# Head norms of a two-part network on one core: the mean of squares from a rounded part and a rest, instead of one single-precision product

## The chip, the cores and the metric

The kernel runs on one core of a Trainium2 chip, as one program for the whole network. The metric is the device time of one execution in microseconds (us), lower is better; three runs of the kernel before had a median of 3151.2 us (3149.58 to 3152.61).

## What is computed

The reference is a network of two parts with two layers each, on 512 tokens of width 1024. All of it is in single precision (f32). The change touches one place of the second part: in differential attention, the query and key of each of 4 heads are two vectors of 64 elements per token, and each of those is divided by its root mean square:

```python
q = rmsnorm(da_q.reshape(B, S, DA_HEADS, 2, DA_QK_DIM), da_q_norm_g[l]) * (DA_QK_DIM ** -0.5)
k = rmsnorm(da_k.reshape(B, S, DA_HEADS, 2, DA_QK_DIM), da_k_norm_g[l])
v = da_v.reshape(B, S, DA_HEADS, DA_V_DIM)
o_da = diff_attention(q, k, v, lam, bias_dist)
```

`DA_QK_DIM` is 64 and there are two layers, so there are 8 such tiles of 128 channels by 512 tokens (q and k of 4 heads) in each of two layers: 16 in all.

## The kernel before

Everything is held transposed: channels on the 128 partitions, tokens (512) in the free dimension. A weight matrix comes in units of 128 x 1024 through a ring of DMA buffers. Single-precision products are made of three products in the format `float32r`, a rounded form of f32 (fp32r in the rows): ACT copies a unit into its rounded part `w_hi` (line 313, `split_hi`), DVE subtracts that from the unit to get the rest `w_lo` (line 321, `split_lo`), the activations are split in the same way, and TensorE (PE) adds up hi x hi, lo x hi and hi x lo in one PSUM bank (lines 340 to 342, `product`). A projection of one output tile is 8 input tiles by 3 products, 24 matmuls.

Each engine has its own instruction stream, in an order that is fixed when the program is built. `behind(proj, followers)` writes that order: for each tick t of the projection it puts the work of tick t of the projection, and behind it the ticks of the followers that are due by then. Engines wait for each other by semaphores alone; an engine whose next instruction waits does nothing else meanwhile.

The stage of the second part that matters here projects 26 tiles. Of the first twelve, tiles 0, 3, 6, 9 are the queries of heads 0 to 3, tiles 1, 4, 7, 10 the keys, the others the values. DVE takes each out of PSUM (line 666, which also multiplies by the factor of the layer's norm and raises the semaphore `copied`). `head_norms` works behind this in ticks n = 0 to 8. I call what belongs to one tile a step, steps 0 to 7. Step n belongs to projected tile 3 * (n // 2) + n % 2, and its tick stands behind the projection's tick 3 * (n // 2) + n % 2 + 1. So on PE its mean product stands behind the product of the *following* tile. In a step:

- ACT squares the tile (line 1874), PE multiplies the squares by a constant 128 x 128 matrix of ones or 1/64 in two blocks (line 1884, bank 3), which spreads the sum over the partitions;
- one tick later ACT takes logarithm and exponential (lines 1867, 1869) for the inverse root, and DVE multiplies the tile by it (lines 1902, 1905), raising `normed`.

GpSimd (POOL) adds the causal mask to four bias tiles in tick 0 (line 1862), after a wait for the bias that a DMA loads, and has no more work in the twelve tiles. The follower `diff`, the attention, starts behind the projection's tick 5; its products stand on PE between projections and behind mean products. The follower `conv` has POOL products later (line 2072, then 2077). In layer 0 of the second part the first two projected tiles are made together (`two_products`, lines 358 to 362), between mean products of the norm ahead (line 988), so that PE has nothing between them and step 0's mean product.

Of the kernel before, what the change touches and what calls it, by code (L numbers as in the profile page):

```python
# [28 lines left out]
F32 = mybir.dt.float32  # L29
F32R = mybir.dt.float32r  # L30
BF16 = mybir.dt.bfloat16
ACT = mybir.ActivationFunctionType
ALU = mybir.AluOpType
AX_X = mybir.AxisListType.X

P = 128
# [13 lines left out]
SLOT = 2 * UNIT  # L50
RING = 3
AHEAD = 3
SEMS = (72, 58)
TILES = 63
NEG = -1.0e30
LAM_INIT = [0.8 - 0.6 * float(np.exp(-0.3 * l)) for l in range(DEPTH)]
# [152 lines left out]
class Core:  # L209


    def __init__(self, nc, ctx, wts):
# [24 lines left out]
        self.mask_loaded, self.rows_loaded, self.halved = sem("mask_loaded"), sem("rows_loaded"), sem("halved")  # L237
        self.pools = [[sem(f"stage{p}_{i}") for i in range(SEMS[p])] for p in range(2)]
        self.past, self.cleared, self.entered = sem("past"), sem("cleared"), sem("entered")
# [43 lines left out]
    def sem(self):  # L283
        self.next_sem += 1
        return self.pools[self.stage % 2][self.next_sem - 1]
# [1559 lines left out]

def head_norms(k, l, copied, loaded, lam_v, lam_p, sq, bank):

    squared, mean_done, logged, inverse, masked, normed, lam_sum, lam_exp, chain = (k.sem() for _ in range(9))
    src = [k.tile(4 * (n % 2) + n // 2) for n in range(8)]
    lam = k.small[:, 40:44]

    def gpsimd(pool, n):
        if n == 0:
            pool.wait_ge(loaded, 80)
            for h in range(4):  # L1860
                own = k.tile(30 + h)[:, T - P:T]
                pool.tensor_tensor(own, own, k.mask[:, T - P:T], ALU.add).then_inc(masked, 1)

    def scalar(act, n):
        if n >= 1:
            act.wait_ge(mean_done, n)
            act.activation(sq[(n - 1) % 2], k.bank(bank), ACT.Ln, bias=k.eps(64e-6 if n % 2 else 1e-6)).then_inc(logged, 1)
            act.wait_ge(logged, n)
            act.activation(sq[(n - 1) % 2], sq[(n - 1) % 2], ACT.Exp, scale=-0.5).then_inc(inverse, 1)
        if n < 8:  # L1870
            act.wait_ge(copied, 3 * (n // 2) + n % 2 + 1)
            if n >= 2:
                act.wait_ge(normed, n - 1)
            act.activation(sq[n % 2], src[n], ACT.Square).then_inc(squared, 1)
        if n == 1:
            act.wait_ge(lam_sum, 2)
            act.activation(lam[:, 0:2], lam[:, 0:2], ACT.Exp).then_inc(lam_exp, 1)

    def tensor(pe, n):
        if n < 8:  # L1880
            pe.wait_ge(squared, n + 1)
            if n >= 1:
                pe.wait_ge(logged, n)
            pe.matmul(k.bank(bank), k.c("mean64" if n % 2 else "sum64"), sq[n % 2], start=True, stop=True).then_inc(mean_done, 1)  # L1884

    chains = []

    def vector(dve, n):
        if n == 0:
            chains.append(Chain(dve, chain))  # L1890
            ch = chains[0]
            dve.wait_ge(loaded, 80)
            lp = lam_v.rearrange("p (a b c) -> p a b c", a=2, b=2)
            ch.then(dve.tensor_tensor(lam_p.rearrange("p (a c) -> p a c", a=2), lp[:, :, 0, :], lp[:, :, 1, :], ALU.mult))
            dve.reduce_sum(lam[:, 0:1], lam_p[:, 0:64], AX_X).then_inc(lam_sum, 1)
            dve.reduce_sum(lam[:, 1:2], lam_p[:, 64:128], AX_X).then_inc(lam_sum, 1)
        ch = chains[0]
        if n >= 1:
            m, rs = n - 1, sq[(n - 1) % 2]
            dve.wait_ge(inverse, n)  # L1900
            if m % 2 == 0:
                dve.scalar_tensor_tensor(out=src[m], in0=src[m], scalar=k.v("da_q_g", l), in1=rs,
                                         op0=ALU.mult, op1=ALU.mult).then_inc(normed, 1)
            else:
                dve.scalar_tensor_tensor(out=src[m], in0=src[m], scalar=k.v("da_k_g", l), in1=rs,
                                         op0=ALU.mult, op1=ALU.mult).then_inc(normed, 1)
        if n == 2:

            dve.wait_ge(lam_exp, 1)
            ch.then(dve.tensor_tensor(lam[:, 2:3], lam[:, 1:2], lam[:, 0:1], ALU.subtract))  # L1910
            ch.then(dve.tensor_scalar(lam[:, 3:4], lam[:, 2:3], -LAM_INIT[l], None, ALU.add))

    w = Work(9, tensor, scalar, vector, gpsimd)
    w.normed, w.masked, w.nlam = normed, masked, lam[:, 3:4]
    return w
# [264 lines left out]
def program(nc, wts, x_in, const_in, mask_in, vec_in, onehot_in, relb_in, lora_in, lam_in, out, bias_rows_dram, bias_dram):  # L2180
    with ExitStack() as ctx:
# [29 lines left out]
        for l in range(DEPTH):  # L2211
            n, act, up = second_block(k, l, n, hidden if l == 0 else act, up, const_in, lam_in, bias_dram, out)
# [10 lines left out]
def mlp_down(k, n, hidden, up, half, stats=None):  # L2223
    down = project_residual(k, n, None, hidden, ALPHA if half == 0 else 1.0, units=2, rhs_ready=up.out_lo,
                            stats=stats,
                            free=lambda pe, t: pe.wait_ge(up.relu_done, MLP_HALF - 7 + t))
    return down, n + 2 * DT
# [158 lines left out]
def ffn_down(k, l, n, act, up, half):  # L2386
    def up_left(pe, t):
        last = max(f for f in range(FFN_HALF) if f % 4 == t // 2)
        pe.wait_ge(up.finished, last + 1)

    down = project_residual(k, n, None, act, 1.0, units=2, rhs_ready=up.out_lo, free=up_left,
                            squares=bool(half and l + 1 < DEPTH), acc=k.tile(0), sq=[k.tile(2), k.tile(3)])
    return down, n + 2 * DT


def second_block(k, l, n, act, up, const_in, lam_in, bias_dram, out):
# [4 lines left out]
    if l == 0:  # L2401
        moments = Moments(k, k.tile(2), k.tile(0), tiles(35, 37), DT)
        last, n = mlp_down(k, n, act, up, 1, moments)
    else:
        last, n = ffn_down(k, l - 1, n, act, up, 1)
    begun = n
    bias_loaded, constants_loaded = k.sem(), k.sem()
    lam_v, lam_p = k.tile(39)[:, 0:256], k.tile(39)[:, 256:384]
# [22 lines left out]
    else:  # L2431
# [5 lines left out]
        bank_free = lambda pe, t: pe.wait_ge(last.added, 7 + t) if t < 2 else None  # L2437
    proj = project(k, n, None, h, place, turned=[12 + t for t, c in enumerate(MIX_ORDER) if c < 16], cos="cos2", sin="sin2", rows=P,
                   rhs_ready=norm.out_lo, factor=rstd, between=between, bank_free=bank_free, two=norm.out_hi if l == 0 else None)
    heads = head_norms(k, l, proj.copied, bias_loaded, lam_v, lam_p, [k.tile(37), k.tile(38)], 3)  # L2440

    def constants_ready(eng):
        if l == 0:
# [72 lines left out]
    def y_ready(act, i):  # L2516
        if i == 0:
# [5 lines left out]
                         sq=tiles(0, 2), early=2)  # L2523
# [5 lines left out]
    h, act = k.halves(28, DT), k.halves(5, FFN_HALF)  # L2529
# [12 lines left out]
    down, n = ffn_down(k, l, n, act, up, 0)  # L2542
# [7 lines left out]
    final, n = ffn_down(k, l, n, act, up, 1)  # L2550
# [108 lines left out]
```

## Time and profile before

| | us |
|---|---|
| median of three runs | 3151.2 |
| the profiled execution's own time | 3148.18 |
| its span, first to last instruction | 3146.4 |
| PE busy | 3064.1 (97%) |
| DVE busy | 1710.3 (54%) |
| ACT busy | 1145.2 (36%) |
| POOL busy | 178.7 (6%) |

The span is the time from the first to the last instruction on the core; 1.8 us lie around it. Matmuls are pipelined, and their recorded durations overlap: how fast PE works is read from the starts of successive matmuls, not from the duration of one. A product of two f32 operands is recorded as two matmuls. The granted clock of PE over the whole execution is 0.989 of full speed.

### The profile page before, as it was taken

Reading aid. Unit: us, or ns where it says so; the run is one execution under the profiler, and the core shown is the slowest. Engines: PE = TensorE matmul, PEld = TensorE weight load, DVE = VectorE, ACT = ScalarE, POOL = GpSimd, SP = SyncE. Lnnn points to the kernel's source line nnn. Section 1 sums busy time; section 2 is a strip of 40 time slices with the busy share of each in tenths; the row PEclk is TensorE's granted clock in tenths of the full one; section 3 lists DMA queues with packets and bytes.
Section 4 is the critical chain, followed back from the end, with each engine's and each line's share of the span. In section 5 each row is a group of like instructions: output and inputs, shape, how many; then the busy total and the mean of one; then the engine's idle time right before and its main releaser. Section 6 shows DMA issues by size and latency. Waiting matters only on the chain.

```text
span 3146.4 us, 40453 instructions
## 1 busy us (share of the span) xinstructions
PE 3064.1 (97%) x16496; PEld 2417.0 (77%) x16496; DVE 1710.3 (54%) x2702; ACT 1145.2 (36%) x1827; POOL 178.7 (6%) x129
## 2 busy tenths in 40 slices
PE   8988899999999899999999999999999999999999
PEld 6777678887777678887677788788877768878887
DVE  3766553344777764243457555654644754556463
ACT  4443242233444443132443423332334442343232
POOL 1211100001000020001000001000010000000000
PEclk9999999999999999999999999999999999999999
DMA  4210022222122112222212122223232212222322
GB/s 173 80 55 20 28 81 96 94 94 101 68 69 74 59 62 99 94 94 94 103 67 81 67 94 94 92 78 105 80 125 73 69 66 94 95 93 85 110 84 77
DMA packets 41556, 264.77 MB, mean 84 GB/s; under 512 B 4600, under 2 KB 4984, under 8 KB 13980
## 3 DMA queue, kind: packets, MB, share of 16 engines
q1 hardware_dynamic: 41364, 262.18, 24.4%
q8 instruction: 131, 2.15, 0.3%
q14 instruction: 53, 0.43, 0.0%
q10 hardware_dynamic: 8, 0.01, 0.0%
HBM read 260.07 MB, written 3.42 MB: 84 GB/s over the span
## 4 chain that ended last, share of the span: by engine, by line
PE 81%; DVE 5%; ACT 2%; issue 1%; DVEq 0%; ACTq 0%
PE psum L340 24%; PE psum L342 24%; PE psum L341 24%; PE psum L1047 1%; DVE tiles L1111 1%; PE psum L2124 1%; PE psum L2125 1%; PE psum L2126 1%; PE psum L1056 1%; ACT tiles L1087 1%; PE psum L1038 1%; DVE w_lo L321 1%; PE psum L695 1%; PE psum L1884 0%; PE psum L362 0%
## 5 line engine op out<-in xcount | busy, mean ns | idle before, releaser
L340 PE MATMUL psum<-hi,w_hi 128*128 128x512 f32 x3608 | 1444.9, 400 | 16.8 <-DVE lo L592 8.7
L342 PE MATMUL psum<-hi,w_lo 128*128 128x512 f32 x3608 | 1425.9, 395 | 0.0
L341 PE MATMUL psum<-lo,w_hi 128*128 128x512 f32 x3608 | 1425.8, 395 | 0.0
L313 ACT ACTIVATE w_hi<-ring 128x1024 fp32r<-128x1024 f32 (+1 forms) x495 | 505.3, 1021 | 899.4 <-PE psum L342 835.1
L321 DVE TENSOR_TENSOR w_lo<-ring,w_hi 128x1024 fp32r<-128x1024 f32 (+1 forms) x495 | 592.9, 1199 | 429.1 <-ACT w_hi L313 429.0
L340 PEld LDWEIGHTS psum<-hi,w_hi 128*128 128x128 f32 x3608 | 677.4, 188 | 188.5 <-DVE lo L592 9.3
L341 PEld LDWEIGHTS psum<-lo,w_hi 128*128 128x128 f32 x3608 | 677.5, 188 | 167.4 <-issue 6.7
L342 PEld LDWEIGHTS psum<-hi,w_lo 128*128 128x128 f32 x3608 | 676.8, 188 | 165.7
L784 DVE SCALAR_TENSOR_TENSOR xT<-xT,psum 128x512 f32<-128x512 f32 x96 | 65.9, 686 | 208.7 <-PE psum L342 208.7
L1087 ACT ACTIVATE tiles<-tiles,small 128x256 f32<-128x256 f32 (+3 forms) x176 | 94.9, 540 | 152.7 <-DVE small L1111 152.4
L1778 DVE TENSOR_TENSOR tiles<-tiles 128x512 f32<-128x512 f32 x64 | 44.3, 693 | 169.9 <-ACT tiles L1770 169.9
L1770 ACT ACTIVATE tiles<-psum 128x512 f32<-128x512 f32 x64 | 38.2, 598 | 212.0 <-PE psum L342 209.2
L1074 ACT ACTIVATE tiles<-psum 128x128 f32<-128x128 f32 (+1 forms) x80 | 35.0, 438 | 186.8 <-PE psum L1038 186.8
L2154 DVE TENSOR_TENSOR psum<-psum,tiles 128x512 f32<-128x512 f32 x48 | 33.6, 699 | 116.1 <-PE psum L342 116.0
L1047 PE MATMUL psum<-tiles 128*128 128x256 f32 (+7 forms) x352 | 89.8, 439 | 0.0
L1111 DVE CUSTOM_DVE_ANT_0 tiles<-psum,tiles 128x128 f32<-128x128 f32 (+3 forms) x96 | 44.1, 484 | 68.7 <-PE psum L1047 68.7
L800 POOL TENSOR_TENSOR tiles<-tiles 128x512 f32<-128x512 f32 x18 | 29.9, 1664 | 830.6 <-ACT tiles L759 830.6
L1056 PEld LDWEIGHTS psum<-tiles 128*128 128x128 f32 x400 | 53.9, 193 | 21.8 <-ACT tiles L1074 17.5
L1816 ACT ACTIVATE hi<-tiles 128x512 fp32r<-128x512 f32 x44 | 27.8, 632 | 113.0 <-DVE tiles L1837 113.0
L1809 ACT ACTIVATE tiles<-psum,vec 128x512 f32<-128x512 f32 x44 | 34.3, 779 | 95.2 <-DVE psum L1822 95.2
L829 POOL TENSOR_TENSOR tiles<-xT 128x512 f32<-128x512 f32 x4 | 7.0, 1751 | 1025.4 <-DVE xT L784 1025.4
L1056 PE MATMUL psum<-tiles 128*128 128x128 f32 x400 | 61.6, 285 | 2.5 <-ACT tiles L1078 2.5
(265 smaller groups left out, 2542.8 us busy)
## 6 DMA issues: line engine op xcount, KB each, us to landing
ring<-in_weights SPq DMA_DIRECT2D x211, 1024.0 KB, 4.8
ring<-in_weights SPq DMA_DIRECT2D x28, 704.0 KB, 4.0
ring<-in_weights SPq DMA_DIRECT2D x4, 896.0 KB, 4.5
ring<-in_weights SPq DMA_DIRECT2D x3, 832.0 KB, 4.4
xT<-in_x SPq DMA_DIRECT2D x8, 256.0 KB, 6.3
tiles<-bias_repeated SPq DMA_DIRECT2D x8, 256.0 KB, 6.7
out<-xT SPq DMA_DIRECT2D x8, 256.0 KB, 2.8
held<-in_const SPq DMA_DIRECT2D x1, 1344.0 KB, 7.9
```

Of the source, the lines that this page charges most:

```text
L313: act.activation(self.w_hi[:, n % AHEAD, 0:UNITS[n] * P], self.raw(n), ACT.Copy).then_inc(self.hi_ready, 1)
L321: dve.tensor_tensor(self.w_lo[:, n % AHEAD, w], self.raw(n), self.w_hi[:, n % AHEAD, w].bitcast(F32), ALU.subtract).then_inc(self.lo_ready, 1)
L340: pe.matmul(out, hi, rhs.hi(first + at), start=(at == 0), stop=False)
L341: pe.matmul(out, hi, rhs.lo(first + at), start=False, stop=False)
L342: last = pe.matmul(out, lo, rhs.hi(first + at), start=False, stop=(at == end))
L784: dve.scalar_tensor_tensor(out=k.x(t), in0=k.x(t), scalar=scale, in1=k.bank(t % nb), op0=ALU.mult, op1=ALU.add).then_inc(added, 1)
L1047: pe.matmul(s_bank[g][:, lo:hi], q[:, i * P:(i + 1) * P], key[:, lo:hi], start=True, stop=True).then_inc(scores_done, 1)
L1056: last = pe.matmul(o_bank[:, i * P:(i + 1) * P], heads[h][1][:, b], probT[u % 2][:, b], start=(j == 0), stop=(j == i))
L1087: act.activation(prob[g][:, lo:hi], prob[g][:, lo:hi], ACT.Exp, bias=s[:, top:top + 1], scale=-1.0, accum_out=s[:, 3 + g:4 + g]).then_inc( ...
L1111: dve.tensor_tensor_reduce(out=prob[g][:, span], in0=s_bank[g][:, span], in1=bias[:, end - ((i + 1) * P - first(i)):end], scale=-scale, sc ...
L1770: act.activation(buf[t % 2], k.bank(t % 8), ACT.Relu).then_inc(relu_done, 1)
L1778: dve.tensor_tensor(buf[t % 2], buf[t % 2], buf[t % 2], ALU.mult).then_inc(squared, 1)
```

## The change

The squares are split like all other operands of a projection. ACT writes the square straight into the rounded format (`hi`); POOL squares the same tile in full precision into the old f32 tile (`sq`), then subtracts the rounded square from it and rounds the result (`lo`); PE makes two products, ones x hi and ones x lo, with the matrix of ones copied once per layer into the rounded format by ACT (`ones`). A new semaphore `rest` counts POOL's instructions. ACT's square no longer waits for `normed` of two steps earlier but for the mean product of two steps earlier; that wait for `normed` moves to POOL's square.

```diff
-def head_norms(k, l, copied, loaded, lam_v, lam_p, sq, bank):
+def head_norms(k, l, copied, loaded, lam_v, lam_p, sq, hi, lo, ones, bank):
...
-    squared, mean_done, logged, inverse, masked, normed, lam_sum, lam_exp, chain = (k.sem() for _ in range(9))
+    squared, mean_done, logged, inverse, masked, normed, lam_sum, lam_exp, chain, rest = (k.sem() for _ in range(10))
...
                 pool.tensor_tensor(own, own, k.mask[:, T - P:T], ALU.add).then_inc(masked, 1)
+        if n < 8:
+            pool.wait_ge(copied, 3 * (n // 2) + n % 2 + 1)
+            if n >= 2:
+                pool.wait_ge(normed, n - 1)
+            pool.tensor_tensor(sq[n % 2], src[n], src[n], ALU.mult).then_inc(rest, 1)
+            pool.wait_ge(rest, 2 * n + 1)
+            pool.wait_ge(squared, n + 3)
+            pool.tensor_tensor(lo[n % 2], sq[n % 2], hi[n % 2].bitcast(F32), ALU.subtract).then_inc(rest, 1)
 
     def scalar(act, n):
+        if n == 0:
+            act.activation(ones[:, 0:P], k.c("sum64"), ACT.Copy).then_inc(squared, 1)
+            act.activation(ones[:, P:2 * P], k.c("mean64"), ACT.Copy).then_inc(squared, 1)
...
             if n >= 2:
-                act.wait_ge(normed, n - 1)
-            act.activation(sq[n % 2], src[n], ACT.Square).then_inc(squared, 1)
+                act.wait_ge(mean_done, n - 1)
+            act.activation(hi[n % 2], src[n], ACT.Square).then_inc(squared, 1)
...
     def tensor(pe, n):
         if n < 8:
-            pe.wait_ge(squared, n + 1)
+            pe.wait_ge(squared, n + 3)
             if n >= 1:
                 pe.wait_ge(logged, n)
-            pe.matmul(k.bank(bank), k.c("mean64" if n % 2 else "sum64"), sq[n % 2], start=True, stop=True).then_inc(mean_done, 1)
+            mean = ones[:, n % 2 * P:(n % 2 + 1) * P]
+            pe.matmul(k.bank(bank), mean, hi[n % 2], start=True, stop=False)
+            pe.wait_ge(rest, 2 * n + 2)
+            pe.matmul(k.bank(bank), mean, lo[n % 2], start=False, stop=True).then_inc(mean_done, 1)
```

Three places of the streams show what moves. The first is POOL in the stage of layer 0, from the mask sums of tick 0 on (`stage1_9` is the bias load, `stage1_30` is `copied`, 33 `squared`, 38 `normed`, 42 `rest`, 55 and 56 a semaphore of `conv`):

```order
 L1862 TENSOR_TENSOR tiles<-tiles,mask 128x128 [waits stage1_9]
 L1862 TENSOR_TENSOR tiles<-tiles,mask 128x128 x3
-L2072 TENSOR_TENSOR tiles<-tiles 128x512 [waits stage1_30] x2
-L2077 TENSOR_TENSOR tiles<-tiles 128x512 [waits stage1_55,stage1_30] x2
+L1867 TENSOR_TENSOR tiles<-tiles 128x512 [waits stage1_30]
+L1870 TENSOR_TENSOR lo_4537<-tiles,hi_4534 128x512 [waits stage1_33,stage1_42]
+L1867 TENSOR_TENSOR tiles<-tiles 128x512 [waits stage1_30]
+L1870 TENSOR_TENSOR lo_4537<-tiles,hi_4534 128x512 [waits stage1_33,stage1_42]
+L1867 TENSOR_TENSOR tiles<-tiles 128x512 [waits stage1_38,stage1_30]
```

Where POOL went from the mask sums to the products of `conv`, it now has eight pairs, a square (line 1867 of the changed kernel) and a subtraction (line 1870), and only then `conv`'s products.

The second is PE in layer 0 around step 0, before and then of the change (`stage1_33` is `squared`, `stage1_42` is `rest`):

```order
L362 MATMUL psum<-lo_4532,w_hi 128x512
L988 MATMUL psum<-tiles,common 128x512 [waits stage1_22]
L1884 MATMUL psum<-tiles,common 128x512 [waits stage1_33]
L340 MATMUL psum<-hi_4531,w_hi 128x512 [waits lo_ready]
L341 MATMUL psum<-lo_4532,w_hi 128x512
```

```order
L362 MATMUL psum<-lo_4533,w_hi 128x512
L988 MATMUL psum<-tiles,common 128x512 [waits stage1_22]
L1896 MATMUL psum<-hi_4534,lo_4539 128x512 [waits stage1_33]
L1898 MATMUL psum<-lo_4537,lo_4539 128x512 [waits stage1_42]
L340 MATMUL psum<-hi_4532,w_hi 128x512 [waits lo_ready]
```

The one mean product has become two (lines 1896 and 1898, on the tile of ones, here called `lo_4539`), the second with a wait for POOL, and the next projection stands behind that wait.

The third is ACT in layer 0 at step 0, before and then of the change (`stage1_30` is `copied`, `stage1_34` is `mean_done`):

```order
L313 ACTIVATE w_hi<-ring 128x1024 [waits unit_used,slot_filled0]
L1874 ACTIVATE tiles<-tiles 128x512 [waits stage1_30]
L313 ACTIVATE w_hi<-ring 128x1024 [waits unit_used,slot_filled0]
L1867 ACTIVATE tiles<-psum,common 128x512 [waits stage1_34]
L1869 ACTIVATE tiles<-tiles 128x512 [waits stage1_35]
```

```order
L313 ACTIVATE w_hi<-ring 128x1024 [waits unit_used,slot_filled0]
L1874 ACTIVATE lo_4539<-common 128x128
L1875 ACTIVATE lo_4539<-common 128x128
L1885 ACTIVATE hi_4534<-tiles 128x512 [waits stage1_30]
L313 ACTIVATE w_hi<-ring 128x1024 [waits unit_used,slot_filled0]
L1878 ACTIVATE tiles<-psum,common 128x512 [waits stage1_34]
```

The two copies of the matrices stand ahead of the first square; the rest of ACT's order is the same.

## Rows read from the trace of the kernel before

**Rows 1.** The page, part 4: the chain that ended last, by engine.

```profile
PE 81%; DVE 5%; ACT 2%; issue 1%; DVEq 0%; ACTq 0%
```

**Rows 2.** Timeline of PE, layer 0: start us, us, engine, line, operands.

```profile
1558.51 0.40 PE L342 MATMUL psum<-hi,w_lo 128*128 128x512 f32 x1
1558.74 1.02 PE L1884 MATMUL psum<-tiles,common 128*128 128x512 f32 x2
...
1559.83 0.39 PE L341 MATMUL psum<-lo,w_hi 128*128 128x512 f32 x1
...
1570.55 0.40 PE L342 MATMUL psum<-hi,w_lo 128*128 128x512 f32 x1
```

**Rows 3.** POOL sums of two tiles, one line: ns min/median/max.

```profile
L834 POOL TENSOR_TENSOR tiles<-tiles x24: 1282/1305/2362, 384.4 to 1510.6; 128x512 f32<-128x512 f32 x24
```

**Rows 4.** Timeline: a POOL product of `conv` behind its tile's copy.

```profile
1648.56 0.69 DVE L666 TENSOR_TENSOR tiles<-psum,tiles 128x512 f32<-128x512 f32 x1
1649.16 1.22 DVE L321 TENSOR_TENSOR w_lo<-ring,w_hi 128x1024 fp32r<-128x1024 f32 x1
1649.32 2.19 POOL L2072 TENSOR_TENSOR tiles<-tiles 128x512 f32<-128x512 f32 x1 [111.55 <-DVE tiles L666]
```

**Rows 5.** Timeline of PE and DVE at step 0, layer 0.

```profile
1550.69 0.69 DVE L666 TENSOR_TENSOR tiles<-psum,tiles 128x512 f32<-128x512 f32 x1 [6.03 <-ACT tiles L966]
1551.64 1.23 DVE L321 TENSOR_TENSOR w_lo<-ring,w_hi 128x1024 fp32r<-128x1024 f32 x1 [0.26 <-ACT w_hi L313]
1552.18 1.13 PE L1884 MATMUL psum<-tiles,common 128*128 128x512 f32 x2 [2.90 <-ACT tiles L1874]
...
1553.96 1.22 DVE L321 TENSOR_TENSOR w_lo<-ring,w_hi 128x1024 fp32r<-128x1024 f32 x1
```

**Rows 6.** Timeline of POOL, PE and DVE at step 0, layer 1.

```profile
2353.05 1.81 POOL L1862 TENSOR_TENSOR tiles<-tiles,mask 128x128 f32<-128x128 f32 x4 [15.16 <-DMA tiles<-bias_repeated]
...
2354.12 1.02 PE L1884 MATMUL psum<-tiles,common 128*128 128x512 f32 x2
...
2355.47 1.22 DVE L321 TENSOR_TENSOR w_lo<-ring,w_hi 128x1024 fp32r<-128x1024 f32 x1 [0.46 <-ACT w_hi L313]
```

**Rows 7.** Timeline of DVE and PE at step 5, layer 0.

```profile
1594.91 0.69 DVE L666 TENSOR_TENSOR tiles<-psum,tiles 128x512 f32<-128x512 f32 x1
1595.51 1.22 DVE L321 TENSOR_TENSOR w_lo<-ring,w_hi 128x1024 fp32r<-128x1024 f32 x1
1596.64 0.75 DVE L1902 SCALAR_TENSOR_TENSOR tiles<-tiles,vec 128x512 f32<-128x512 f32 x1
...
1597.70 1.02 PE L1884 MATMUL psum<-tiles,common 128*128 128x512 f32 x2
```

**Rows 8.** Timeline, layer 0: copy and mean product of steps 4, 6 and 7.

```profile
1584.90 0.69 DVE L666 TENSOR_TENSOR tiles<-psum,tiles 128x512 f32<-128x512 f32 x1 [2.11 <-PE psum L342]
...
1590.30 1.02 PE L1884 MATMUL psum<-tiles,common 128*128 128x512 f32 x2
...
1611.13 0.68 DVE L666 TENSOR_TENSOR tiles<-psum,tiles 128x512 f32<-128x512 f32 x1
...
1613.26 1.02 PE L1884 MATMUL psum<-tiles,common 128*128 128x512 f32 x2
...
1617.47 0.69 DVE L666 TENSOR_TENSOR tiles<-psum,tiles 128x512 f32<-128x512 f32 x1
...
1621.87 1.02 PE L1884 MATMUL psum<-tiles,common 128*128 128x512 f32 x2
```

**Rows 9.** Stretches: us; busy of PE, PEld, DVE, ACT, POOL; granted clock, DMA, GB/s.

```profile
188.80:192.30 3.50, 0.00 (x0) 0.00 (x0) 1.26 (x2) 1.50 (x2) 0.00 (x0) 0.96 0.00 0
192.40:195.40 3.00, 3.00 (x22) 2.34 (x24) 0.00 (x0) 0.60 (x1) 0.00 (x0) 0.50 0.95 314
361.20:366.40 5.20, 0.00 (x0) 0.00 (x0) 4.75 (x8) 2.78 (x4) 0.00 (x0) 0.97 0.00 0
1549.40:1552.10 2.70, 0.00 (x0) 0.00 (x0) 1.15 (x2) 2.67 (x5) 0.00 (x0) 1.00 0.00 0
```

More of the change, by code:

```diff
@@ L52 @@
 AHEAD = 3
-SEMS = (72, 58)
+SEMS = (72, 59)
 TILES = 63
@@ L2439, in second_block @@
                    rhs_ready=norm.out_lo, factor=rstd, between=between, bank_free=bank_free, two=norm.out_hi if l == 0 else None)
-    heads = head_norms(k, l, proj.copied, bias_loaded, lam_v, lam_p, [k.tile(37), k.tile(38)], 3)
+    heads = head_norms(k, l, proj.copied, bias_loaded, lam_v, lam_p, [k.tile(37), k.tile(38)], *([parts(0), parts(1)] for parts in (k.halves(26, 2).hi, k.halves(26, 2).lo)),
+                       k.halves(42, 1).lo(0), 3)
     def constants_ready(eng):
```

## The prediction

> **What bounds the kernel now.** I read the page's chain first: PE holds 81% of what ended last [rows 1], so a microsecond taken from PE's stream is a microsecond of the kernel, and so is one in which PE waits. Then the timeline of PE around the mean products. Matmul durations overlap, so starts count: the second matmul of a projection starts at 1559.83 and the 48th at 1570.55 (two projections of 24, with nothing between) [rows 2], 10.72 us for 46 steps, a pitch of 0.233 us. Across a mean product, two such matmuls (L342, then L340) and the pair L1884 between them lie from 1558.51 to 1559.83 [rows 2]: 1.32 us, less two steps of 0.233, leaves 0.85 us for one single-precision mean product. Of the 16 mean products PE waited for only one, 2.90 us in layer 0, step 0 [rows 5].
>
> Then the timelines of DVE and POOL in the same stretch: when is a tile copied out of PSUM, and when does PE reach its mean product? That gap is all that the new POOL pair gets.
>
> **What the change removes.** Each mean product goes from 0.85 us to two products of 0.233 us, 0.47. That gives 0.39 us, for 16 of them 6.2 us, if PE never waits.
>
> **What it adds on PE: a wait for POOL.** Behind the waiting second product stands PE's whole stream, so a late POOL is paid in full. POOL needs, from the end of the copy, a square and a subtraction.
>
> *One POOL operation.* The profile has POOL operations of the same size: 1.28 us at best, 1.30 in the median, 2.36 at worst [rows 3]. What makes the difference can be seen in a product that starts 0.07 us behind its tile's copy, the very place of the new square: it takes 2.19 us [rows 4]. Beside it ran DVE's w_lo of 1.22 us, with 1.06 us of overlap. So 1.06 us beside an instruction with two SBUF inputs cost 0.89 us, 0.84 for each microsecond. The copy itself reads PSUM and one tile. I take 1.30 us plus 0.84 of every overlap with w_lo or the norm's multiplication (0.75 us, two SBUF tiles). The nearest bounds are 1.28 (no hold at all) and 2.36 (always the worst row). That POOL squares, or rounds its result to fp32r, no row shows; I take it as free, since DVE's rounding w_lo runs at the rate of its other operations (1.22 us for 1024 columns against 0.69 for 512) [rows 4].
>
> A note in the Trainium skill, "Advanced Engine Details and Errata", VectorE Performance Modes, says that POOL is disturbed by Vector instructions in a two-port mode, and its table has no such mode for a two-tensor instruction; by it w_lo would leave POOL alone and the sum would be that of the second rival below. The same skill's "GPSIMD Engine Reference", Key points, adds Vector instructions with two SBUF inputs, and the 2.19 us beside w_lo agrees with that page.
>
> *Steps 5, 6 and 7.* The copy is followed at once by w_lo and then by the norm's multiplication [rows 7]. Square: 2.19 + 0.84 x 0.75 = 2.82; subtraction 1.30; three handovers of 0.07: 4.33 us from the copy's end to the second product, and 0.23 us until PE is free.
> - Step 5: copied at 1595.60, so PE free at 1600.16. Now it is free at 1597.70 + 0.85 = 1598.55 [rows 7]: 1.6 us lost.
> - Step 6: copied at 1611.81, free at 1616.37, now 1614.11 [rows 8]: 2.3 us lost.
> - Step 7: copied at 1618.16, free at 1622.72, now 1622.72 [rows 8]: nothing either way.
>
> *Steps 1 to 4.* Step 4 is the tightest with 4.71 us from copy (1585.59) to PE's arrival (1590.30) [rows 8]; 4.33 fits. Steps 1 and 2 have about as much, step 3 more. Four times 0.39: 1.55 us won.
>
> *Step 0, layer 0.* PE already waits here. Copied at 1551.38; the square starts at 1551.45, wholly beside the first w_lo (1.23 us [rows 5], hold 1.03): ends 1553.78. The subtraction from 1553.85 lies beside the second w_lo (1553.96, 1.22 us): ends 1556.17. PE free at 1556.47, now 1552.18 + 0.85 = 1553.03 [rows 5]: 3.4 us lost. ACT's two copies of the matrix stand ahead of its square here, but the rounded square is needed only when POOL's own is done, 2.3 us after the copy, so they are covered; without that cover they would cost their own length, under half a microsecond (an estimate: each has a quarter of a square's columns).
>
> *Step 0, layer 1.* POOL's queue decides. Its mask sums wait for the bias and end at 2354.86, behind PE's arrival at 2354.12 [rows 6]. Square from 2354.86, beside w_lo (2355.47, 1.22 us): ends 2357.18; subtraction, with DVE now waiting for the norm, 2358.55; PE free at 2358.85, now 2354.97: 3.9 us lost.
>
> Layer 1's steps 1 to 7 have the gaps of layer 0 (within 0.05 us). So: layer 0, 3.4 - 1.55 + 1.6 + 2.3 = 5.75; layer 1, 3.9 - 1.55 + 1.6 + 2.3 = 6.25; together 12.0 us lost.
>
> **The clock.** After PE had been idle for some 3.2 us the granted clock fell to its lower level (1.2 GHz, 0.50) in one place, and only after 4.9 in another (0.96 of 3.50 us, 0.97 of 5.20); it stayed there for about 3 us of work; 2.7 us of idling at step 0 in layer 0 did not lower it [rows 9]. Afterwards PE would idle there for some 3 us, make one product, and idle for 3.5 more: I take a fall, half of 3 us of work lost, 1.5. In layer 1 the idle time is 4.3 us, between the two cases: half of that, 0.8. The waits of steps 5 and 6 (some 2 and 2.6 us) are below the case without a fall.
>
> **Sum.** 12.0 + 2.3 = 14.3 us on top of 3148.2, the profiled execution's own time (span 3146.4 and 1.8 around it), 3162.5. The median of the runs is 3.0 us above that execution, so 3165.5.
>
> Nothing else is paid: the longer POOL stream ends before `conv`'s first product in its tick 15, ACT's wait for the mean product instead of `normed` ends sooner, and what the attention does behind a late mean product moves with PE.
>
> **Rivals.**
> 1. *The rests come in time everywhere.* Then only the gain is left: 3151.2 - 6.2 = 3145. It needs a pair of POOL operations within about 2.1 us of the copy at steps 5 and 6 (gaps 2.10 and 1.45 [rows 7, 8]), under 1.1 us each, when the fastest of 24 was 1.28 [rows 3]; and at step 0 of layer 1 even that would not do, since the mask sums come first. It is the case on the other side, and decides when POOL's time per operation falls under 0.7 us.
> 2. *POOL is not held up by DVE.* 1.28 us each, 2.77 from copy to second product: step 5 +0, step 6 +0.7, step 7 -0.39, steps 1 to 4 -1.55, so -1.2 a layer; step 0 +1.35 and +2.8. Together +1.7 without a fall of the clock: 3153. Against it stands the 2.19 us [rows 4].
> 3. *POOL is slower than assumed* (rounding, or DVE in its way throughout): 2.36 us each, 4.93 from the copy: steps 5 to 7 +2.2, +2.9, +0.6, steps 1 to 4 still -1.55, step 0 +3.5 and +5.0: 16.8, with 3.0 for two falls of the clock 19.8: 3171. Here step 4 is just in time (4.93 against 4.71 + 0.23), and any more makes steps 1, 2 and 4 late too.
> 4. *The products don't get shorter*, if PE takes the new pair in two passes each like the f32 product: the 6.2 us of gain are missing from the forecast, 3172. The rows of the same formats in `product` are single ones with a pitch of 0.233 [rows 2], so I give this little.
>
> **How the numbers follow.** This kernel's measurement can tell about 0.2%, 6.3 us, from no change. The forecast (POOL late at steps 0, 5 and 6) 0.70, most of it between 3158 and 3170; rival 1 0.03; rival 2 0.10; rival 3 0.13; rival 4 0.04. Faster is rival 1: 0.03. Same is rival 2 and a little of the forecast: 0.12. Slower 0.85. The range goes from rival 2, just left out at its lowest, to a little above rivals 3 and 4: 3154 to 3173.
>
> **What would show it.** In the profile after: mean products as single matmuls with successors 0.23 us behind; POOL with 32 more operations of about 1.3 to 2.9 us, the squares longer than the subtractions; PE idle before the second mean product at steps 0, 5 and 6 of either layer (some 3.5, 2 and 2.6 us) with POOL's subtraction as the releaser, and none at steps 1 to 4; the granted clock at 0.50 behind step 0. The prediction is wrong if POOL's squares beside w_lo take 1.3 us, if POOL's pair takes over 5 us (then steps 1, 2 and 4 wait as well), or if the clock falls behind each of the waits.

## The result, and the profile after

The changed kernel takes 3167.73 us in the median of 6 runs (3163.89 to 3170.06), the kernel before 3149.94 in 6 runs (three of them those of the table above): a ratio of 1.0055 [1.0045, 1.0065]. The profiled execution of after took 3169.69 us, with a span of 3167.9.

The page of after, its chain by engine; it answers to [rows 1].

```profile
PE 79%; DVE 5%; ACT 2%; issue 2%; POOL 1%; DVEq 0%; ACTq 0%; POOLq 0%
```

POOL, absent from the chain of before, now holds 1% of it: its own instructions are part of what PE waited for. The waits of PE, of after (us in total, times, longest):

```profile
PE psum L1898 <- POOL lo L1870: 11.5, 6, 3.5
...
PE psum L1896 <- ACT hi L1885: 3.3, 1, 3.3
```

L1896 is the product of the rounded squares, L1898 that of the rest. Of 16 rests 6 come late, steps 0, 5 and 6 of either layer. Where they are in time, the pair is as short as hoped. Timeline of PE in after, step 7, layer 0:

```profile
1632.07 0.39 PE L1896 MATMUL psum<-hi,lo 128*128 128x512 f32 x1
1632.30 0.40 PE L1898 MATMUL psum<-lo,lo 128*128 128x512 f32 x1
1632.53 0.39 PE L340 MATMUL psum<-hi,w_hi 128*128 128x512 f32 x1
```

Both products have successors 0.23 us behind them, 0.46 us where [rows 2] gave 0.85.

POOL's two new lines in after, all 16 of each (ns min/median/max):

```profile
L1867 POOL TENSOR_TENSOR tiles<-tiles x16: 1038/1042/1954, 1555.3 to 2439.2; 128x512 f32<-128x512 f32 x16
L1870 POOL TENSOR_TENSOR lo<-tiles,hi x16: 1287/1654/2122, 1556.5 to 2442.0; 128x512 fp32r<-128x512 f32 x16
```

The square, whose two operands are one tile, is cheaper than every sum of two tiles in [rows 3]: 1.04 us against 1.28. That it multiplies instead of adding is not the reason, since POOL's products of two different tiles take as long as the sums; one line of them, of before:

```profile
L1336 POOL TENSOR_TENSOR tiles<-tiles x4: 1287/1294/1307, 102.8 to 173.3; 128x512 f32<-128x512 f32 x4
```

Timeline of DVE, POOL and PE in after, step 5 of layer 0; it answers to [rows 7]:

```profile
1600.60 0.68 DVE L666 TENSOR_TENSOR tiles<-psum,tiles 128x512 f32<-128x512 f32 x1
1601.20 1.22 DVE L321 TENSOR_TENSOR w_lo<-ring,w_hi 128x1024 fp32r<-128x1024 f32 x1
1601.36 1.95 POOL L1867 TENSOR_TENSOR tiles<-tiles 128x512 f32<-128x512 f32 x1 [5.67 <-DVE tiles L666]
1602.33 1.53 DVE L1916 SCALAR_TENSOR_TENSOR tiles<-tiles,vec 128x512 f32<-128x512 f32 x1
...
1603.38 0.39 PE L1896 MATMUL psum<-hi,lo 128*128 128x512 f32 x1
1603.39 1.59 POOL L1870 TENSOR_TENSOR lo<-tiles,hi 128x512 fp32r<-128x512 f32 x1
...
1605.03 0.50 PE L1898 MATMUL psum<-lo,lo 128*128 128x512 f32 x1 [1.27 <-POOL lo L1870]
...
1605.37 0.38 PE L1038 MATMUL psum<-common,tiles 128*128 128x128 f32 x2
```

The square begins behind w_lo and is held up by it (1.95 us, not 1.04); then the norm begins behind the square and is held up in its turn (1.53 us, where [rows 7] had 0.75). From the copy's end (1601.28) to the second product are 3.75 us. PE spends 1605.37 - 1603.38 = 1.99 us on the step, 1.14 more than 0.85. Step 6 has the same pattern, with PE 2.64 us on it and 1.79 lost:

```profile
1618.72 1.95 POOL L1867 TENSOR_TENSOR tiles<-tiles 128x512 f32<-128x512 f32 x1 [13.74 <-DVE tiles L666]
...
1620.09 0.39 PE L1896 MATMUL psum<-hi,lo 128*128 128x512 f32 x1
1620.75 1.59 POOL L1870 TENSOR_TENSOR lo<-tiles,hi 128x512 fp32r<-128x512 f32 x1
...
1622.39 0.50 PE L1898 MATMUL psum<-lo,lo 128*128 128x512 f32 x1 [1.91 <-POOL lo L1870]
...
1622.73 0.49 PE L1038 MATMUL psum<-common,tiles 128*128 128x128 f32 x3
```

Step 0 of layer 0, timeline of after (PE, POOL and DVE); it answers to [rows 5]:

```profile
1555.29 1.04 POOL L1867 TENSOR_TENSOR tiles<-tiles 128x512 f32<-128x512 f32 x1 [13.02 <-DVE tiles L666]
1555.47 1.95 DVE L321 TENSOR_TENSOR w_lo<-ring,w_hi 128x1024 fp32r<-128x1024 f32 x1 [0.26 <-ACT w_hi L313]
1556.41 0.49 PE L1896 MATMUL psum<-hi,lo 128*128 128x512 f32 x1 [3.30 <-ACT hi L1885]
1556.50 2.04 POOL L1870 TENSOR_TENSOR lo<-tiles,hi 128x512 fp32r<-128x512 f32 x1 [0.16 <-ACT hi L1885]
...
1558.59 0.79 PE L1898 MATMUL psum<-lo,lo 128*128 128x512 f32 x1 [1.69 <-POOL lo L1870]
1559.18 0.63 PE L340 MATMUL psum<-hi,w_hi 128*128 128x512 f32 x1
```

Here the square is first and w_lo waits (1.95 us for 1.22); the subtraction then waits for w_lo. Step 0 of layer 1, timeline of POOL and PE; it answers to [rows 6]:

```profile
2365.64 1.82 POOL L1862 TENSOR_TENSOR tiles<-tiles,mask 128x128 f32<-128x128 f32 x4 [15.03 <-DMA tiles<-bias_repeated]
2366.83 0.40 PE L1896 MATMUL psum<-hi,lo 128*128 128x512 f32 x1
2367.41 1.04 POOL L1867 TENSOR_TENSOR tiles<-tiles 128x512 f32<-128x512 f32 x1
2368.53 2.12 POOL L1870 TENSOR_TENSOR lo<-tiles,hi 128x512 fp32r<-128x512 f32 x1
...
2370.71 0.69 PE L1898 MATMUL psum<-lo,lo 128*128 128x512 f32 x1 [3.48 <-POOL lo L1870]
2371.20 0.63 PE L340 MATMUL psum<-hi,w_hi 128*128 128x512 f32 x1
```

Stretches of after behind steps 0 and 6 of layer 0, then of layer 1 (columns as in [rows 9]):

```profile
1558.00:1562.00 4.00, 3.41 (x8) 2.74 (x9) 3.95 (x6) 1.94 (x4) 2.72 (x3) 0.57 0.18 25
...
1623.00:1627.00 4.00, 4.00 (x21) 3.47 (x19) 2.00 (x9) 1.98 (x7) 0.00 (x0) 0.57 0.22 92
...
2371.00:2375.00 4.00, 4.00 (x12) 3.12 (x12) 0.75 (x1) 1.94 (x4) 1.94 (x2) 0.59 0.57 231
2436.00:2440.00 4.00, 4.00 (x18) 3.68 (x17) 2.04 (x9) 2.50 (x8) 0.83 (x1) 0.61 0.01 4
```

Four times the granted clock stands near its lower level (1.2 GHz, 0.50) behind a wait; I call such a stretch a fall. Before had 1.00 behind step 0 of layer 0 [rows 9].

**Where the time went.** I measure the part of each layer that the change touches from the start of the last product of the input norm's mean (L988 in layer 0, L718 in layer 1) to the first eight-fold product of the next stage. The two ends in layer 0, timeline of PE in before:

```profile
1548.25 1.02 PE L988 MATMUL psum<-tiles,common 128*128 128x512 f32 x2
...
1724.46 1.04 PE L2007 MATMUL psum<-common,tiles 128*128 128x128 f32 x8
```

In layer 0 this goes from 1548.25 to 1724.46 before (176.21 us), from 1552.08 to 1734.27 after (182.19); in layer 1 181.43 before and 188.90 after. So the change costs 6.0 + 7.5 = 13.5 us there. The other 8.0 of the 21.5 us between the two profiled executions lie where both kernels run the same code: 3.8 ahead of it, 2.9 between the layers, 1.3 behind it.

### The profile page after: what moved, and what is told of

The parts are those of the page before. It is cut to its first block, busy times and chain, and to the rows that moved or that the text cites. A ratio compares the mean times of both kernels' runs of the same rounds, so it can differ in the third digit from the quotient of the medians.

```text
span 3167.9 us, 40522 instructions
## 1 busy us (share of the span) xinstructions
PE 3071.5 (97%) x16496; PEld 2426.3 (77%) x16496; DVE 1721.4 (54%) x2702; ACT 1146.2 (36%) x1831; POOL 225.6 (7%) x161
## 4 chain that ended last, share of the span: by engine, by line
PE 79%; DVE 5%; ACT 2%; issue 2%; POOL 1%; DVEq 0%; ACTq 0%; POOLq 0%
PE psum L340 23%; PE psum L341 23%; PE psum L342 23%; PE psum L1047 1%; DVE tiles L1111 1%; ACT tiles L1087 1%; PE psum L2139 1%; PE psum L2140 1%; PE psum L2138 1%; PE psum L1056 1%; PE psum L1038 1%; DVE w_lo L321 1%; PE psum L358 1%; PE psum L695 1%; PE psum L362 1%
```

## The experiments

Again, late, before_late and norest ran on one chip (before 3149.79 us, 26 runs), the last four on another (before 3150.99, 30 runs), so medians of the two groups are compared through the before of each. "Part" is the stretch just defined, from each profile, for layers 0 and 1.

| kernel | us, median (range) | ratio to before | part 0 | part 1 |
|---|---|---|---|---|
| before (first profile) | 3149.94 (3148.33 to 3152.61) | | 176.21 | 181.43 |
| after (first profile) | 3167.73 (3163.89 to 3170.06) | 1.0055 [1.0045, 1.0065] | 182.19 | 188.90 |
| again | 3162.26 (3160.71 to 3165.2) | 1.0036 [1.0024, 1.0049] | 181.91 | 188.68 |
| late | 3142.77 (3141.53 to 3146.54) | 0.9977 [0.9967, 0.9986] | 170.63 | 178.89 |
| before_late | 3147.28 (3145.0 to 3150.67) | 0.9991 [0.9982, 1.0] | 173.02 | 181.44 |
| norest | 3147.52 (3143.95 to 3151.94) | 0.9992 [0.9983, 1.0001] | 175.00 | 178.27 |
| mask_after | 3156.63 (3155.08 to 3162.25) | 1.0016 [1.0007, 1.0025] | 181.94 | 182.01 |
| late56 | 3156.17 (3154.5 to 3160.65) | 1.0014 [1.0005, 1.0023] | 177.13 | 185.21 |
| poolbeside | 3146.8 (3144.76 to 3153.43) | 0.9987 [0.9978, 0.9996] | 173.46 | 178.31 |
| late_norest | 3142.86 (3138.52 to 3146.36) | 0.9972 [0.9961, 0.9982] | 169.85 | 178.28 |

**again**: the changed kernel, unaltered.

> The changed kernel once more, unaltered, to see what of its profile comes back. Theory: PE waits for POOL's rest at steps 0, 5 and 6 of both layers (1.7 and 3.5 us, 1.3, 1.9 in the first profile), the same to 0.1 us each time, and each of them can be followed by a lower clock; the runs spread over some 5 us because it differs from execution to execution where the clock falls in the rest of the program. So 3163 to 3170 us, and the falls behind steps 0 and 6 come back in most executions. Rival: the falls of the clock behind steps 0 and 6 were chance of that one execution, like those of other stages; then they stand elsewhere in this profile, and the waits alone are left as the steady part of the loss.

12.5 us above before this time, not 17.8. PE's waits are the same to 0.1 us, both parts the same to 0.3, and the clock falls behind steps 0 and 6 of both layers once more; the stretch of again behind step 6 of layer 0:

```profile
1620.00:1624.00 4.00, 4.00 (x21) 3.45 (x20) 1.70 (x9) 1.68 (x6) 0.00 (x0) 0.57 0.27 113
```

The low stretches of the first profile between the parts and behind them are not there: the parts are 620.36 us apart here, 623.31 in the first profile of after and 620.40 in that of before. So 13 us come back with the change. What the first profile had on top lies in unchanged code, where falls differ between executions. For the other runs only the mean clock is on record, and it agrees: 0.984 in the three runs of 3169 to 3170 us, 0.986 or 0.987 in the other eight of the two sets (3160.71 to 3165.86).

**late**: every step of the head norms one tick later.

```
-    ... [(heads, lambda u: 3 * (u // 2) + u % 2 + 1), ...
+    ... [(heads, lambda u: 3 * (u // 2) + u % 2 + 2), ...
```

> All of the change, but every step of the head norms stands one tick later behind the projection (one more projected tile, 5.6 us of PE, between the copy and the mean product). The work on each engine is the same; only the waits go. Theory: PE finds each rest done, the loss is gone and the gain of 16 x 0.39 = 6.2 us is left, with 1 to 3 us more from the wait that the kernel before had at step 0 of layer 0: 3141 to 3145 us. Rival 1, that POOL's new work slows DVE and ACT and that this is what costs: the loss stays, above 3160 us. Rival 2, that the two products are no cheaper than the one: about 3150 us.

Faster than both kernels. PE's waits in the profile of late:

```profile
PE psum L1898 <- POOL lo L1870: 0.3, 2, 0.2
```

The 11.5 us are down to 0.3, and the 3.3 us for ACT at step 0 of layer 0 are gone as well, though POOL and DVE still hold each other up: squares take up to 2.03 us, norms up to 1.8. Only the subtractions got shorter, with a median of 1.30 us instead of 1.65. Timeline of late, step 0, layer 0:

```profile
1552.87 1.04 POOL L1867 TENSOR_TENSOR tiles<-tiles 128x512 f32<-128x512 f32 x1 [13.85 <-DVE tiles L666]
1553.05 1.94 DVE L321 TENSOR_TENSOR w_lo<-ring,w_hi 128x1024 fp32r<-128x1024 f32 x1 [0.26 <-ACT w_hi L313]
...
1555.02 1.30 POOL L1870 TENSOR_TENSOR lo<-tiles,hi 128x512 fp32r<-128x512 f32 x1 [1.11 <-ACT hi L1885]
...
1556.09 0.39 PE L1896 MATMUL psum<-hi,lo 128*128 128x512 f32 x1
...
1556.37 0.51 PE L1898 MATMUL psum<-lo,lo 128*128 128x512 f32 x1
```

w_lo is held up just as in after; but a whole projection of PE's work now covers it.

**before_late**: the same delay in the kernel before.

> The kernel before with the same one tick of delay for its head norms, as a control for the run with the changed kernel delayed. Theory: its mean products waited only once (2.9 us, step 0 of layer 0), and the projection that would then come first waits for its own w_lo until 0.7 us after the old mean product began, so at most 1 us is won: 3149 to 3150 us. Rival: the later place itself is worth several us (the wait at step 0, a fall of the clock); then this run gains 3 us or more and the delayed change owes that much to the place, not to the products.

Part 0 is 3.2 us shorter, part 1 the same: the wait of 2.90 us at step 0 of layer 0 [rows 5] is gone, with nothing waiting in its place. I had expected w_lo to hold PE there; it didn't. So the rival's 3 us came, not my 1: the delay alone is worth 3.2 us (2.5 by the medians); the rest of what late gains is the change's.

**norest**: no work on POOL, the second product takes the rounded squares again.

```
-        if n < 8:
-            pool.wait_ge(copied, 3 * (n // 2) + n % 2 + 1)
...
-            pe.wait_ge(rest, 2 * n + 2)
-            pe.matmul(k.bank(bank), mean, lo[n % 2], start=False, stop=True).then_inc(mean_done, 1)
+            pe.matmul(k.bank(bank), mean, hi[n % 2], start=False, stop=True).then_inc(mean_done, 1)
```

> The changed kernel without POOL's squares and subtractions: the second product takes the rounded squares again in place of the rest, so the norms come out wrong by a factor, and PE makes the same two products with no wait for POOL. Theory: the gain alone, 6.2 us, less some 0.4 us for the copies of the matrix ahead of the square in layer 0: 3143 to 3145 us, with no fall of the clock behind steps 0 and 6. Rival: the two products cost as much as the one, or the waits weren't the loss: 3150 us or more.

Without the rests the loss is gone, but the time is 2.5 us above the top of what I expected. Of these 1.5 show in part 0: at step 0 of layer 0 PE waits 3.30 us for ACT's square (2.90 before: the two copies of the matrix stand ahead of it), and the clock falls, which I had not expected. The other 1.0 is not in the parts; part 1 is 3.16 us shorter than before, 8 x 0.395.

**mask_after**: POOL's mask sums of step 0 stand behind its square and subtraction.

```
     def gpsimd(pool, n):
-        if n == 0:
-            pool.wait_ge(loaded, 80)
...
         if n < 8:
...
+        if n == 0:
+            pool.wait_ge(loaded, 80)
...
```

> POOL's four mask sums stand behind its pair of step 0 instead of ahead of it. Theory (in step 0 of layer 1 it is the mask sums that make POOL's pair late, and PE's wait with the fall of the granted clock behind it is paid in full): that wait of 3.5 us shrinks to about 1 us or less, no fall of the clock behind it, layer 1's stretch 4 to 5.5 us shorter than in the changed kernel (188.7 to about 184), whole 3157 to 3159 us; layer 0 as in the changed kernel. Rival (POOL's square and subtraction are late by themselves, beside w_lo): PE still waits 2 to 3 us there and the time stays at 3160 to 3163.

Timeline of mask_after, step 0, layer 1 (L1862 and L1865 are the square and the subtraction here, L1870 the mask sums):

```profile
2359.87 1.04 POOL L1862 TENSOR_TENSOR tiles<-tiles 128x512 f32<-128x512 f32 x1 [11.67 <-DVE tiles L666]
2361.21 1.93 POOL L1865 TENSOR_TENSOR lo<-tiles,hi 128x512 fp32r<-128x512 f32 x1 [0.30 <-ACT hi L1885]
2363.26 1.81 POOL L1870 TENSOR_TENSOR tiles<-tiles,mask 128x128 f32<-128x128 f32 x4
...
2364.65 0.40 PE L1898 MATMUL psum<-lo,lo 128*128 128x512 f32 x1
```

The rest is ready 1.5 us ahead of PE; the wait of 3.5 us was all the mask sums'. Part 1 is 6.7 us shorter than again's, more than expected, for the clock falls neither behind step 0 nor behind step 6, though the waits of steps 5 and 6 stand as they were (1.27 and 1.92 us). Of the 6.7 us, 4.1 are PE's time at step 0 itself (4.54 us in again, 0.46 here), the rest two falls. That the one behind step 6 went because of the mask sums is not shown: it went in layer 0 too, where the new order left PE's waits as they were (3.31, 1.67, 1.27 and 1.91 us). Stretches of mask_after behind steps 0 and 6 of layer 0, then of layer 1:

```profile
1559.00:1566.00 7.00, 6.62 (x16) 5.21 (x17) 3.54 (x6) 1.94 (x4) 5.75 (x7) 0.53 0.43 150
1624.00:1628.00 4.00, 3.51 (x24) 3.01 (x25) 1.17 (x8) 2.24 (x7) 0.44 (x1) 1.00 0.47 199
...
2364.00:2368.00 4.00, 4.00 (x19) 3.23 (x18) 2.92 (x3) 2.89 (x5) 2.46 (x5) 1.00 0.00 0
2426.00:2430.00 4.00, 3.14 (x22) 2.73 (x23) 0.83 (x7) 1.87 (x6) 0.81 (x1) 1.00 0.55 227
```

In layer 0 the fall behind step 0 lasts longer instead, and part 0 is unchanged. Layer 1 is then the changed kernel without a fall, and there the waits account for the whole: part 1 is 0.58 us longer than in before, and 1.14 + 1.79 us lost at steps 5 and 6, less 6 x 0.39 won at the others, make 0.59.

**late56**: only steps 5 and up one tick later (`+ (u >= 5)` in the same line).

> Only steps 5 to 8 of the head norms one tick later. Theory (the waits of 1.3 and 1.9 us before the second products of steps 5 and 6 and the fall of the granted clock behind step 6 are paid in full): all three vanish in both layers, the waits of step 0 stay; 2 x (1.1 + 1.8 + 1.6) = 9 us less than the changed kernel, some 3153 us (3151 to 3156). Rival (the fall of the clock belongs to the stretch and not to the wait of step 6): only the waits go, 5.8 us, 3156 to 3158, with the granted clock still at 0.50 near the end of the head norms.

Waits of PE in late56 (the 5.5 us are those of step 0 in both layers and two of 0.16 to 0.17):

```profile
PE psum L1898 <- POOL lo L1870: 5.5, 4, 3.5
```

The late rests of steps 5 and 6 and the falls behind step 6 are gone. The parts are 4.8 and 3.5 us shorter than again's, 8.3 of the expected 9; the median, each against its own before, is 7.3 lower (6.1 as it stands). In the profiles two falls make up most of what is missing: the one behind step 0 of layer 1 is longer (0.50 over 2362 to 2368), and one more stands between the parts, which are 621.97 us apart, not 620.36. That stretch is unchanged code, and late, before_late and poolbeside have the same fall in it (621.93 to 622.01 us). Stretch of late56:

```profile
1746.00:1752.00 6.00, 5.49 (x17) 3.72 (x18) 1.05 (x4) 2.33 (x4) 0.00 (x0) 0.72 0.01 1
```

The theory's waits are right; its total is not: 3156.17 lies just above its range and in the rival's. But the rival's reading, in which the fall behind step 6 stays, is wrong.

**poolbeside**: POOL's work as in the changed kernel, into tiles that PE does not read; the second product takes the rounded squares again.

```
-            pool.tensor_tensor(sq[n % 2], src[n], src[n], ALU.mult).then_inc(rest, 1)
...
+            pool.tensor_tensor(k.tile(62), src[n], src[n], ALU.mult).then_inc(rest, 1)
...
-            pe.wait_ge(rest, 2 * n + 2)
-            pe.matmul(k.bank(bank), mean, lo[n % 2], start=False, stop=True).then_inc(mean_done, 1)
+            pe.matmul(k.bank(bank), mean, hi[n % 2], start=False, stop=True).then_inc(mean_done, 1)
```

POOL's square waits for its own last subtraction here instead of `normed`, and ACT's square and DVE's norm get a wait for `rest`.

> PE's second product takes the rounded squares a second time and waits for nothing of POOL's (the norms come out off by a factor); POOL still does all squares and subtractions, into tiles that PE does not read, and DVE's and ACT's next steps wait for it where they write what it reads. Theory (POOL's work costs only through PE's wait for it; that it holds up DVE's w_lo and norm is hidden): no wait of PE for POOL, and the time of the run without POOL's work, 3147 us, within 2. Rival (a good part of the loss is that POOL keeps DVE's w_lo and norms back, and PE waits for these): 3151 us or more, with more of PE's waiting put down to DVE.

The time of norest, and part 1 within 0.04 us of norest's: that POOL delays DVE costs nothing by itself. In part 0 it is 1.54 us shorter than norest, and both wait the same 3.3 us for ACT. Stretch of poolbeside behind that wait:

```profile
1555.00:1560.00 5.00, 5.00 (x22) 4.04 (x22) 4.96 (x7) 2.65 (x5) 3.80 (x2) 1.00 0.00 0
```

and of norest:

```profile
1556.00:1559.00 3.00, 3.00 (x8) 2.32 (x8) 1.53 (x2) 1.01 (x3) 0.00 (x0) 0.50 0.39 87
```

One has the fall and the other hasn't: a fall costs 1.5 us.

**late_norest**: norest, one tick later.

> The run without POOL's work (second product on the rounded squares, norms off by a factor), with all head norms one tick later. No wait is left at the mean products, so against the unchanged kernel with the same delay (3147.3) it gives the price of the products alone. Theory (0.39 us for each of 16 mean products, and the delayed changed kernel is short of it by some small waits for POOL): 3141 us, 1.5 less than the delayed changed kernel. Rival (each is worth only 0.30, as the stretches of the delayed kernels differ): 3142.5 us, the same as the delayed changed kernel.

By the median the rival's number came out (3142.86, within the spread of late), though on a chip whose before is 1.2 us slower. The parts say otherwise: against before_late they are 3.17 and 3.16 us shorter, with a granted clock of 1.00 over both parts of both kernels; 6.33 / 16 = 0.396 us for each mean product, the theory's 0.39. And late's parts are 0.78 + 0.61 = 1.4 us longer: PE spends 0.16 to 0.44 us more on five of its mean products (step 0 in layer 0, steps 4 and 5 in both), of which the table of waits counts 0.3 as waiting. No comparison of medians could settle 1.4 us here, with each kernel's runs 5 to 8 us apart.

## Why the prediction was right, and where its steps were off

The forecast's case (POOL late at steps 0, 5 and 6) is the one that came, and its sum for the profiled execution (+14.3) is close to what the two parts grew by (13.5 and, in again, 13.0). But two of its terms are off and cancel: the waits are smaller than predicted, the clock's share larger. That the first median (3167.73) lies so near 3165.5 owes something to falls outside the change: again's 3162.26 is 3.2 below it, and against its own before the first median is 17.8 us longer and again's 12.5, where 14.3 was forecast.

- **Products, 0.39 us each:** right, 0.396.
- **That rests, not POOL's work as such, cost:** right by norest and poolbeside (3147.5 and 3146.8). Rival 1 (rests in time, 3145) was out by 17 to 23 us; its case is what late makes true.
- **POOL's time at steps 5 to 7:** mis-sized. Predicted 4.33 us from copy to second product, measured 3.75. The square was taken as 1.30 us and as held twice, by w_lo and by the norm (2.82 in all). It is 1.04 by itself and 1.95 behind w_lo, and is not held by the norm, since it gets ahead of it. The subtraction, taken as 1.30, took 1.59 beside the end of the norm. So 1.1 and 1.8 us lost at steps 5 and 6 instead of 1.6 and 2.3, and step 7 wins 0.39 instead of nothing. The sign that the squares would be longer than the subtractions failed with it: their medians are 1.04 and 1.65 us.
- **Steps 1 to 4:** right, no wait.
- **Step 0, layer 0:** predicted 3.4 us lost. PE spent 2.90 + 0.85 = 3.75 there [rows 5], and now 3.30 + (1559.18 - 1556.41) = 6.07, so 2.3, 0.4 of which is the clock at its lower level. The step that failed is again the square's hold: POOL came first and made w_lo wait. That the copies of the matrix are covered held for POOL (it waited 0.16 us for ACT) but not for the first product, which starts 0.4 us later.
- **Step 0, layer 1:** predicted 3.9, measured 2371.20 - 2366.83 - 0.85 = 3.5. The cause given, the mask sums ahead in POOL's queue, is shown by mask_after.
- **Waits together:** predicted 12.0, measured 2.3 + 3.5 + 2 x (1.14 + 1.79 - 5 x 0.39) = 7.8.
- **The clock:** predicted 2.3, with falls behind step 0 alone. There were four, behind steps 0 and 6 of both layers, and what is left of the 13.5 us is 5.7, 1.4 for each (a little more, since part of the clock's cost is counted with the waits of step 0). That waits of 2 us leave the clock alone was the failed step: a fall followed the 1.91 us of step 6 in four cases of four (two profiles of the changed kernel), though in neither layer of mask_after. What decides is not settled: the length of the wait alone it is not, since norest and poolbeside differ behind the same 3.3 us.

Rival 2 (POOL not held by DVE) falls by the 1.95 us; rival 3 (2.36 us each) by the table of POOL's lines; rival 4 by the 0.23 us behind each product.

## What to carry to other kernels

When work moves to an idle engine, ask how long its result has between the moment its input is there and the moment PE asks for it, place by place: 16 shorter products were worth 6.3 us, six late rests, with the falls of the clock behind four of them, cost nearly 20, and with one tick of slack (late) all but 1.4 us of the gain was there. Look at what already stands in that engine's queue: the mask sums alone cost 4.1 us at one step, and a fall of the clock behind it. And where single falls of the clock come and go between executions, compare the stretch that the change touches, not only whole times.

## What the runs showed of the hardware beside this

- POOL and a DVE instruction with two SBUF inputs keep each other out, both ways, whichever comes second waiting: w_lo 1.22 to 1.95 us behind a square, the norm 0.75 to 1.53, the square 1.04 to 1.95 behind w_lo. The Trainium skill, "SBUF — State Buffer", the section on SBUF's two separate sides, calls the pair of ports an exclusive lock held for the whole instruction by the one that starts first. The trace agrees nearly: at step 5 w_lo ends at 1602.42, and 1.04 us more would be 1603.46; the square ended at 1603.31.
- A POOL product whose two operands are the same tile takes 1.04 us for 128x512, where a sum or product of two tiles takes 1.28 or 1.29 at best ([rows 3], line 1336 of before).
- A fall of the granted clock cost 1.4 to 1.6 us where it was short (some 3 us at 0.50), 2.9 us where it was longer (between the parts in the first profile of after), and executions of one program differ in which falls they have.
